# Weighted sums of attention issued for two pairs of steps at once, with four buffers of turned weights

### Which function is being tuned?

```python
# 16 heads of 64, 4 key/value heads; q, k, v: (1024, heads, 64)
def stick_breaking(q, k, v):                      # layer 0
    z = q @ k.T * scale
    log_keep = where(past, log_sigmoid(-z), 0)
    between = reverse_cumsum(log_keep) - log_keep
    w = where(past, exp(log_sigmoid(z) + between), 0)
    return w @ v

def forgetting(q, k, v, log_f):                   # layer 1
    cum = cumsum(log_f)
    p = softmax(where(visible, q @ k.T * scale + cum[q_pos] - cum[k_pos], -inf))
    return p @ v

for i in range(2):
    x = x + mixer(rms_norm(x)) @ w_o[i]
    x = x + conv_ffn(rms_norm(x))
```

### What was edited?

TensorE issues the weighted sums of two pairs one behind the other after every fourth step, where it issued one pair after every second. `wt` has four buffers; the two new ones lie in spare memory that the layer doesn't use otherwise. The copies into `wt` wait for the sums of four pairs ago, the first of two sums waits for the stores of all pairs before it, and the second has no such wait. ScalarE and VectorE store the sums of two pairs in one place every fourth step; ScalarE's copy waits until both sums are made. The last two pairs are stored at the end of the layer, where it was the last one.

```diff
             wt = [at(f"wt0_{l}", ..., R2 + 2 * TILE), tile("wt1", [P, PAIR_COLS], end=W)]
+            wt += [at(f"wt{2 + j}_{l}", [P, PAIR_COLS], SPARE + j * PAIR_COLS * 4) for j in range(2)]
...
                     def values(p):
-                        if p >= 1:
+                        if p >= 2 and p % 2 == 0:
                             pe.wait_ge(s_o, p)
...
-                                                    wt[p % 2][:, wt_columns(2 * p + e, j, j + 1)], start=(m < 2), stop=True,
+                                                    wt[p % 4][:, wt_columns(2 * p + e, j, j + 1)], start=(m < 2), stop=True,
...
                     # TensorE's loop over steps N
-                        if N >= 2 and N % 2 == 0:
+                        if N >= 4 and N % 4 == 0:
+                            values(N // 2 - 2)
                             values(N // 2 - 1)
...
                     # copy_turned of VectorE and of ScalarE
-                                if N >= 4:
-                                    dve.wait_ge(s_pv, N // 2 - 1)
+                                if N >= 8:
+                                    dve.wait_ge(s_pv, N // 2 - 3)
...
                     # VectorE's loop
-                        if N >= 3 and N % 2 == 1:
-                            store_o((N - 3) // 2)
+                        if N >= 5 and N % 4 == 1:
+                            store_o((N - 5) // 2)
+                            store_o((N - 5) // 2 + 1)
...
+                    store_o(PAIRS - 2)
                     store_o(PAIRS - 1)
...
                     def store_right(p):
-                        act.wait_ge(s_pv, p + 1)
+                        act.wait_ge(s_pv, 2 * (p // 2) + 2)
...
                     # ScalarE's loop
-                        if N >= 3 and N % 2 == 1:
-                            store_right((N - 3) // 2)
+                        if N >= 5 and N % 4 == 1:
+                            store_right((N - 5) // 2)
+                            store_right((N - 5) // 2 + 1)
...
+                    store_right(PAIRS - 2)
                     store_right(PAIRS - 1)
```

More of the change, by code:

```diff
@@ L1419, in attention @@
             wt = [at(f"wt0_{l}", [P, PAIR_COLS], R2 + 2 * TILE), tile("wt1", [P, PAIR_COLS], end=W)]
+            wt += [at(f"wt{2 + j}_{l}", [P, PAIR_COLS], SPARE + j * PAIR_COLS * 4) for j in range(2)]
+            assert 2 * PAIR_COLS * 4 <= POOL_SCRATCH_FREED
             assert (PAIR_COLS + 6 * P) * 4 <= 2 * TILE
@@ L1783, in copy_turned @@
                                 j0, j1 = blocks_of(N, g)
-                                if N >= 4:
-                                    dve.wait_ge(s_pv, N // 2 - 1)
+                                if N >= 8:
+                                    dve.wait_ge(s_pv, N // 2 - 3)
                                 dve.wait_ge(s_t, g + 1)
-                                nc.vector.tensor_copy(wt[N // 2 % 2][:, wt_columns(N, j0, j1)], t_ps[g % TB][:, 0:(j1 - j0) * P]).then_inc(s_td, 1)
+                                nc.vector.tensor_copy(wt[N // 2 % 4][:, wt_columns(N, j0, j1)], t_ps[g % TB][:, 0:(j1 - j0) * P]).then_inc(s_td, 1)
                     def store_o(p):
@@ L1967, in copy_turned @@
                                 j0, j1 = blocks_of(N, g)
-                                if N >= 4:
-                                    act.wait_ge(s_pv, N // 2 - 1)
+                                if N >= 8:
+                                    act.wait_ge(s_pv, N // 2 - 3)
                                 act.wait_ge(s_t, g + 1)
-                                nc.scalar.activation(wt[N // 2 % 2][:, wt_columns(N, j0, j1)], t_ps[g % TB][:, 0:(j1 - j0) * P], ACT.Copy)\
+                                nc.scalar.activation(wt[N // 2 % 4][:, wt_columns(N, j0, j1)], t_ps[g % TB][:, 0:(j1 - j0) * P], ACT.Copy)\
                                     .then_inc(s_ta, 1)
```

### Where does the old version spend its time?

One profiled execution on the slowest core, in us unless ns is written; L12 is line 12 of the kernel. 1 busy time (PEld: TensorE's weight loads), 2 busy tenths in 40 slices (PEclk: granted clock), 3 DMA queues, 4 the chain that ended last, 5 costly groups with the idle time before them and its releaser, 6 DMA issues. The chain is left out here.

```text
span 2842.7 us, 49256 instructions
## 1 busy us (share of the span) xinstructions
PE 2702.0 (95%) x18940; PEld 2522.2 (89%) x18940; DVE 1387.8 (49%) x2041; ACT 932.5 (33%) x1425; POOL 1001.0 (35%) x583
## 2 busy tenths in 40 slices
PE   8989978899999999999999899788999999999998
PEld 7977646699999999999999777566999999999998
DVE  3157778754434333333552566866343333333345
ACT  4148766632111211112231466355221211111112
POOL 2136657622222222222221466475222232222221
PEclk9999989999999999999999999899999999999999
DMA  4123304410111111111111343243111111111111
GB/s 154 49 64 98 90 21 116 118 60 31 45 54 49 44 44 44 48 55 45 46 37 52 105 128 104 64 139 111 48 44 57 44 44 44 55 48 44 44 45 68
DMA packets 176335, 185.28 MB, mean 65 GB/s; under 512 B 30326, under 2 KB 165967, under 8 KB 175860
## 3 DMA queue, kind: packets, MB, share of 16 engines
q1 hardware_dynamic: 173580, 172.66, 19.5%
q10 hardware_dynamic: 2448, 9.44, 1.0%
q0 software_dynamic: 144, 1.05, 0.1%
HBM read 173.24 MB, written 10.04 MB: 64 GB/s over the span
## 5 line engine op out<-in xcount | busy, mean ns | idle before, releaser
L484 PE MATMUL psum<-x_hi,w_hi 128*128 128x344 f32 x2688 | 577.1, 323 | 9.0 <-POOL w_lo L535 7.6
L484 PE MATMUL psum<-x_lo,w_hi 128*128 128x344 f32 x2688 | 571.0, 321 | 0.0
L484 PE MATMUL psum<-x_hi,w_lo 128*128 128x344 f32 x2688 | 568.7, 320 | 0.0
L484 PEld LDWEIGHTS psum<-x_hi,w_hi 128*128 128x128 f32 x2688 | 450.7, 189 | 11.3 <-issue 9.7
L484 PEld LDWEIGHTS psum<-x_lo,w_hi 128*128 128x128 f32 x2688 | 455.3, 189 | 0.0
L484 PEld LDWEIGHTS psum<-x_hi,w_lo 128*128 128x128 f32 x2688 | 449.0, 188 | 0.0
L1128 POOL TENSOR_TENSOR act_lo<-gate,act_hi 128x1032 fp32r<-128x1032 f32 x44 | 106.3, 2415 | 705.0 <-ACT act_hi L1086 705.0
L938 POOL TENSOR_TENSOR w_lo<-raw,w_hi 128x2048 fp32r<-128x2048 f32 x44 | 203.4, 4623 | 418.3 <-ACT w_hi L934 418.3
L1141 DVE TENSOR_TENSOR xT<-psum,xT 128x1032 f32<-128x1032 f32 x168 | 206.9, 1232 | 261.4 <-PE psum L484 257.2
L2059 POOL TENSOR_SCALAR rows<-rows,stat 128x128 f32<-128x128 f32 (+7 forms) x128 | 219.4, 1724 | 146.6 <-DVE stat L1778 145.8
L1149 DVE TENSOR_TENSOR a_pad<-psum,rstd 128x1032 f32<-128x1032 f32 x44 | 54.2, 1233 | 384.5 <-PE psum L484 384.5
(11 more groups left out here) (252 smaller groups left out, 4179.6 us busy)
## 6 DMA issues: line engine op xcount, KB each, us to landing
kpage<-in_cache_k_dram SPq DMA_DIRECT2D x256, 128.0 KB, 2.0
vpage<-in_cache_v_dram SPq DMA_DIRECT2D x256, 128.0 KB, 2.0
raw<-in_ffn_w_a_dram SPq DMA_DIRECT2D x22, 1024.0 KB, 5.0
raw<-in_ffn_w_b_dram SPq DMA_DIRECT2D x22, 1024.0 KB, 5.0
raw<-in_ffn_w_down_dram SPq DMA_DIRECT2D x22, 1024.0 KB, 4.8
raw<-in_w_qkv_dram SPq DMA_DIRECT2D x10, 1024.0 KB, 5.0
ncum<-ncum_scratch ACTq DMA_DIRECT2D x16, 512.0 KB, 3.9
raw<-in_w_o_dram SPq DMA_DIRECT2D x6, 1024.0 KB, 5.1
```

The source lines that it names most:

```text
L484: last = nc.tensor.matmul(out[:, c, 0:NG], w[:, k, cols], r(k)[:, c * NG:(c + 1) * NG], start=(k == 0 and part == 0), stop=(k == kt - 1 an ...
```

### What were the times without the change?

| | |
|---|---|
| profiled execution | 2844.47 us, span 2842.7 us |
| TensorE matmul, weight load busy | 2702.0 us (95%), 2522.2 us (89%) |
| VectorE, ScalarE, GpSimd busy | 1387.8 us (49%), 932.5 us (33%), 1001.0 us (35%) |
| products of weights and values (L1601), 2304 of them | 172.7 us busy, 285 ns each |
| turning of rows (L1586), 1152 | 187.2 us busy; 31.2 us of idle time before them until GpSimd's rows were ready |
| scores (L1569), 384 | 157.0 us busy; 22.0 us of idle time until VectorE's scan had read older scores |

### What was predicted before the run?

The prediction took TensorE as nearly full in the attention steps' first half and waiting more later. Gains of 9.5 and 6.0 us less costs of 1.6 and 8 us gave about 6 us less: 2837 us, between 2823 and 2853.

### What happened to the run time?

New time over old: 1.0107, so slower.

The kernel takes 2874.1 us after the change (median of 4 runs, 2869.84 to 2878.34) beside 2843.35 us before: ratio 1.0107, 95% interval 1.0094 to 1.0119. The prediction was 2837 us. The profiled execution took 2878.34 us.

A forecast was written before the change was run, and what follows sets the result against it.

The forecast's parts named there:

- nothing charged in the stick-breaking layer: Stick-breaking layer's steps without a weighted sum: no cost, since it looks three steps ahead and scores and turning cover most.
- 8 us for steps without a sum: Forgetting layer's 32 groups of four steps: uneven work costs an average of 0.25 us each, 8 us.
- the chain that I had named: Forgetting layer: ScalarE copies turned rows, takes the exponential two steps on, GpSimd scales it before TensorE can turn that step.
- The saved starts: TensorE before the weighted sums: 64 of 128 calls lose their start, at 0.15 us each, saving an estimated 9.5 us.
- 6.0 us for waits for stores: TensorE's waits for the sums of the pair before to be stored should go, saving 6.0 us.
- The way in which I saw it end slower: Forgetting layer's chain already as long as two steps with one sum: up to 0.8 us lost per group, about 2854 us.
- The end of the layers: At each layer's end one more pair is summed and stored last: an estimated 0.8 us each, 1.6 us in all.

### Why was the prediction wrong?

**The main cause.** Of every four steps, step 4k now has the products of two pairs (36), and step 4k+2, which had 18, has none. There they had covered the time in which the other engines empty PSUM, above all in the stick-breaking layer (layer 0): its steps grew from 388.6 to 415.5 us, by 26.9 of the 33.9 us between the two traces. With all else of the change kept, buffers and later sums included, but one pair after every second step, the kernel took 2844.06 us, as before the change (ratio 0.9998, 0.9989 to 1.0008), where the change took 2874.1 us. With the second pair moved from step 4k to step 4k+1, so that no 36 products stand in a row and step 4k+2 still has none, it took 2874.05 us. Two stores in a row don't do it: with the stores two steps apart it took 2879.73 us. Nor does what stands behind the 36 products: with the turning of cached keys moved ahead of them it took 2876.82 us.

**How it costs.** In steps 4 to 55 of the stick-breaking layer, where the cached keys are turned too, step 4k took 1.42 us more for the pair that it got and step 4k+2 only 1.30 us less; but step 4k+3 then took 1.49 us more, 1.16 us of it idle. TensorE came to the transposes of step 4k+3 early and found the PSUM bank that they need still full, since ScalarE copies the turned keys of step 4k+2 behind two sigmoids (0.81 and 0.80 us at 768 columns). In step 27 it stood for 1.07 us before the fifth transpose; before the change 18 products of 1.30 us ran in that time. Waits for ScalarE's copies of keys in this part of the layer went from 0.2 to 11.2 us, for VectorE's copies of turned weights from 1.5 to 5.0 us. In the layer's last part it is the scores that wait for the scan: 13.0 us before, 22.0 us after.

The Trainium skill ("Trainium Kernel Development and Optimization", section Best Practices) says that consistent bubbles can mean that SBUF or PSUM ran out. The trace agrees: TensorE stands idle in step 4k+3 in 12 of 13 groups of four steps, for a mean of 1.71 us, and in the wait of step 27 all three transpose banks hold blocks that are copied out from 270.42 us on. The Trainium skill also says ("TensorE: Matmul & The Clock Gate", section Architectural detail) that ScalarE and VectorE take their queue strictly in order. The trace agrees here too: the copy of keys starts at 270.42 us, behind both sigmoids, while its input is there at 269.32 us.

**The wait is a balance, not one bad order.** With ScalarE's copies of these keys moved ahead of the two sigmoids, the transposes' wait for them left the list, and the kernel took 2900.9 us: the keys' turning then waited 20.8 us for VectorE's copies of scores, which stand behind a scan that stands behind the sigmoid. Of the orders that were run, only the one with products in step 4k+2 lost nothing.

**The step that cost most: nothing charged in the stick-breaking layer.** I charged 8 us for steps without a sum, all in the forgetting layer, and nothing in the stick-breaking layer, where I took it that scores made three steps ahead and the turning cover such steps. Its stretch grew by 26.9 us. The scores ahead don't bear on the three transpose banks that ScalarE and VectorE must empty, and where the cached keys are turned ScalarE was already busy for 131.57 of 171.00 us, 77%, before the change. I read the chain of the forgetting layer, and never asked which engine must empty what TensorE fills.

**The forgetting layer was right in kind and in size.** Joined there alone, the kernel lost 5.6 us (2849.37 us beside 2843.79 us), near the 8 us charged. TensorE's wait for GpSimd's finished rows, the chain that I had named, grew there from 31.2 to 47.3 us, though the layer's stretch grew by only 7.3 us.

**The saved starts: most of them were never lost time.** I counted 9.5 us for 64 starts fewer, from 19.1 us of idle time without a releaser, and 6.0 us for waits for stores. The 19.1 us stood before weight loads, and earlier matmuls ran meanwhile for most of it. The matmuls' own idle time before these products was 6.6 us, nearly all of it waits for stores, and it fell to 0.0. So the 6.0 us was right, and the 9.5 us came from a row misread. Without it the sum would have been 3.6 us slower, still far from 30.8. What the 6.6 us gave back can't be seen in the total.

**The way in which I saw it end slower** gave 2854 us, nearer to the 2874.1 us measured, but by another cause: a chain in the forgetting layer as long as two steps, with 26 us lost there. That layer's stretch grew by 7.3 us. The direction was met by luck.

**The end of the layers** was charged with 1.6 us. The kernel with one pair at a time, which also stores its last two pairs there, shows no loss that could be measured.

**What stays open.** In steps 4 to 55 of the stick-breaking layer, 14.0 of the 17.7 us are idle time; the rest goes with matmuls that took longer at a lower granted clock, and what made the clock fall was not tried by itself. More transpose banks would test the cause from the other side; the kernel uses all eight banks, so that wasn't tried.

### What carries over to other kernels?

Before two pieces of work of the fullest engine are joined, ask what the other engines did while the second piece ran where it stood: if they emptied that engine's buffers, its place was its use, and what joining saves comes back as a wait at the next full buffer. Read it from the timeline of one period: the instruction to be moved, and every copy that runs beside it and frees a bank. Idle time listed before one line is a gain only if the engine that does the work stood idle (weight loads here stood still while matmuls ran), and if the next wait behind it does not end at the same moment as before.

### What did the runs show of the hardware?

Weight loads run beside matmuls: of 21.3 us of gaps before the weight loads of the products with the values, matmuls ran for 15.1 us before the change, and for all 5.4 us after it. Such a gap is no idle time of the matmuls.

TensorE's clock fell more often. After a wait of 1.51 us for ScalarE's keys (to 202.7 us) and during one of 1.43 us for VectorE's scores (to 204.7 us), the granted clock fell to the lower of its two levels:

```profile
204.00:211.00 7.00, 6.31 (x40) 4.54 (x42) 4.08 (x7) 3.00 (x6) 4.50 (x4) 0.51 0.31 90
```

The columns are those of the stretches above: 0.51 is the mean granted clock, so nearly all of these 7 us ran at 1.2 and not at 2.4 GHz. Before the change one wait of 1.42 us stood there, to 204.0 us, and the lower level was granted for 3.4 us. The Trainium skill ("TensorE: Matmul & The Clock Gate", section What's actually happening) knows these two states only, and the trace agrees: it has 1.0 and 0.5 and nothing between.

Between the steps 0 and 56 of layer 0 the lower level was granted for 10.2 us before and 34.1 us after the change, and TensorE's busy time where the cached keys are turned rose by 6.1 us for the same matmuls. The waits alone don't set that: four kernels without products in step 4k+2 all had 24 to 25 us of idle time in steps 4 to 55, but the lower level was granted for 17.1 us (stores apart), 27.3 (keys turned ahead of the sums), 30.6 (second pair one step later) and 34.1 us (the change), and steps 0 to 56 took 184.1, 186.9, 189.0 and 190.4 us.
